# Issuing the next Q/K projection ahead of each RoPE step on TensorE

## The chip, the cores and the metric

One program runs on all 8 NeuronCores of one Trainium2 chip. Cores 0 to 3 (one die) each take four prompt sequences of 256 tokens, cores 4 to 7 (the other die) one sample sequence of 1024 tokens each, so every core has 1024 tokens. The weights are the same for all, and no core talks to another. The metric is the device time in microseconds (us) of the slowest core.

## The reference, cut to what matters

Two layers (DEPTH = 2) are run. In each, one projection of the layer-normed input gives the inputs of four mixers, and the attention mixer takes queries and keys through a rotary embedding (RoPE) on the sample path:

```python
h = layer_norm(x) * (1.0 + scale1) + shift1
proj = h @ p["w_in"]
a, s, q, k, v, cv, gates = jnp.split(proj, IN_SPLITS, axis=-1)
...
attn = latent_attention(rope_2d(q), rope_2d(k), v, k_ctx, v_ctx, p["attn_sink"])
...
def rot(xp, pos):
    ang = pos.astype(jnp.float32)[:, None] * inv[None, :]
    ...
    return jnp.concatenate([x1 * cos - x2 * sin, x2 * cos + x1 * sin], axis=-1)
...
x = layer_norm(ALPHA * x + gate1 * (merged @ p["w_out"]), p["ln1_g"], p["ln1_b"])
h = layer_norm(x) * (1.0 + scale2) + shift2
f = conv_ffn(h, p["ffn_w_up"], p["ffn_dw"], p["ffn_db"], p["ffn_w_down"])
```

There are 8 query heads and 2 key heads of 128 channels, so 10 heads per layer go through projection and RoPE.

## The kernel before

Activations lie feature-major: 128 channels on the partitions, 1024 tokens along the free dimension. A projection of one head (`proj_fm`) is 32 matmuls of 128x512: 16 slices of the 2048 input channels, for each of two halves of the tokens. It fills two neighbouring banks of PSUM. `hT` (in the buffer `hbuf`) is the layer-normed input, the weights come from `arena`.

The program is written out by hand, one list of instructions per engine in the order of the Python code. Each engine runs its list in order. A bookkeeper adds a semaphore wait where an instruction reads or writes what another engine or a DMA still holds; PSUM banks are held exclusively, so two readers of one bank also follow each other. Nothing is reordered, with one exception: a weight load (`wload`, three buffers in turn) is put into POOL's list two loads early, where the load before the last was asked for. It waits there until the last matmul that reads its buffer has ended.

The stage that the change touches stands in `build_layer`, once per layer, after the pooling mixer and ahead of the attention. For each of the ten heads (indices 0 to 7 for the queries in four weight blocks `blk` of two heads, 8 and 9 for the keys) it does:

1. TensorE: `proj_fm` into banks 0 and 1 (head even) or 2 and 3 (head odd). 32 matmuls.
2. ScalarE: copies both banks to bf16 (`qr`, two buffers). One instruction of 128x1024, which I call the copy.
3. VectorE: multiplies the banks by `cosT` into `t1` (one buffer).
4. TensorE: two matmuls of 128x512 with the constant `rotP_b` (in `cstsb`) and `qr`, into banks 4 and 5. I call them the rotation.
5. VectorE: multiplies banks 4 and 5 by `sinT` into `t2`, then adds `t1` and `t2` into `qT` or `kT`.

Then follow the loop that projects K and V token-major (256 matmuls of 128x256 over banks 0 to 3 in turn, each bank copied out by ScalarE, V also by VectorE), and the attention itself (64 steps, banks 4 to 7).

Of the kernel before, what the change touches and what calls it, by code (L numbers as in the profile page):

```python
# [14 lines left out]
KC = 16  # L15
# [228 lines left out]
def ck(n):  # L244
    if int(os.environ.get('KSTOP', '0')) == n:
        raise StopBuild()
# [296 lines left out]
def build_layer(K, P, l, env):  # L543
# [235 lines left out]
    build_s5_run(K, P, l, env)  # L779
    ck(5)  # L780
    build_mixers(K, P, l, env)
    ck(9)
    build_merge_ffn(K, P, l, env)
# [124 lines left out]
def build_mixers(K, P, l, env):  # L908
    E = types.SimpleNamespace(**env)
    A = K.A  # L910
    hT, b_h = env["_h"]
# [38 lines left out]
    for half in range(2):  # L950
        wt, wb = K.wload(E.w_in[l][:, half * 256:(half + 1) * 256], KC, 256)
        for m in range(2):
            g = half * 2 + m
            pv, pbs = K.proj_fm(wt, wb, KC, m * 128, hT, b_h, m)
# [4 lines left out]
    for g, w in enumerate((2, 4, 8, 16)):  # L959
# [7 lines left out]
        n = 272  # L967
        step = 1
        while step < w:
# [4 lines left out]
            n = n2  # L974
# [16 lines left out]
    qT, b_q = A.alloc("qT", 0, [128, 8, NT], BF16)  # L991
    kT, b_k = A.alloc("kT", 16 * KB_, [128, 2, NT], BF16)
# [46 lines left out]
    def rope(pv, pbs, dst, bdst, idx):  # L1039
        qr, bqr = A.alloc(f"qraw{idx}", 52 * KB_ + (idx % 2) * 2048, [128, NT], BF16)  # L1040
        t1, bt1 = A.alloc(f"ropt{idx}", 56 * KB_, [128, NT], F32)
        K.cp("act", qr, pv, pbs, [bqr])
        K.tt("dve", t1, pv, cosT, ALU.mult, pbs + [b_cos], [bt1])
        for tt in range(2):
            K.mm(K.bank(4 + tt), E.rotP_b, qr[:, tt * 512:(tt + 1) * 512], True, True, [E.b_rot, bqr], [K.pb[4 + tt]])
        t2, bt2 = A.alloc(f"ropu{idx}", 60 * KB_, [128, NT], F32)
        K.tt("dve", t2, K.ps_t[:, 4 * 512:6 * 512], sinT, ALU.mult, [K.pb[4], K.pb[5], b_sin], [bt2])
        K.tt("dve", dst, t1, t2, ALU.add, [bt1, bt2], [bdst])

    idx = 0  # L1050
    for blk in range(4):
        wt, wb = K.wload(E.w_in[l][:, 1024 + blk * 256:1024 + (blk + 1) * 256], KC, 256)
        for m in range(2):
            pv, pbs = K.proj_fm(wt, wb, KC, m * 128, hT, b_h, m)
            ck(711)
            rope(pv, pbs, qT[:, blk * 2 + m, :], b_q, idx)
            ck(712)
            idx += 1
    ck(72)
    wk, wkb = K.wload(E.w_in[l][:, 2048:2304], KC, 256)  # L1060
    for m in range(2):
        pv, pbs = K.proj_fm(wk, wkb, KC, m * 128, hT, b_h, m)
        rope(pv, pbs, kT[:, m, :], b_k, idx)
        idx += 1
    ck(73)
    wv, wvb = K.wload(E.w_in[l][:, 2304:2560], KC, 256)
    for tt in range(8):
# [305 lines left out]
```

How the kernel before makes its waits and increments, by code:

```python
                def body(e):  # L169
                    for waits, emit, key, inc in items:
                        if waits is None:
                            continue
                        for k, v in waits:
                            e.wait_ge(sems[k], v)
                        if emit is None:
                            continue
                        inst = emit(e)
                        inst.then_inc(sems[key], inc)
```

## Time and profile before

| what | value |
|---|---|
| time, median of 2 runs | 7087.04 us (6982.16 and 7191.92) |
| time of the profiled execution | 6603.24 us |
| span of its slowest core (1) | 6601.7 us; the eight cores 6541.4 to 6601.7 us |
| TensorE busy | 4584.0 us, 69% of the span |
| VectorE busy | 2410.9 us, 37% |
| ScalarE busy | 1317.5 us, 20% |
| GpSimd busy | 932.7 us, 14% |
| mean granted TensorE clock, by core | 0.807 to 0.811 |

The profiled execution is 483.8 us shorter than the median of the two runs. Its 1.5 us beyond the span lie around the program. "Busy" is time inside instructions; matmuls are pipelined and their ends are modelled, so a row of 32 matmuls is read best by the distance between its start and the start of the next row. The granted clock is a share of 2.4 GHz.

### The profile page before, as it was taken

The numbers are of one execution on the slowest core, as the hardware profiler recorded it, in microseconds if no ns is written. First come the engines' busy times: TensorE is split into PE (matmuls) and PEld (weight loads), VectorE is DVE, ScalarE is ACT, GpSimd is POOL, SyncE is SP. The second block draws the span as 40 slices with busy tenths as digits, with TensorE's granted clock in tenths as the row PEclk, the third lists the DMA queues.
The fourth block names the chain that finished last, engine by engine and source line by source line (L and its number), as shares of the span: only waits on it lengthen the run. The fifth ranks groups of instructions, "written<-read, shape, count | busy, mean of one in ns | idle before, by whom it ended". The sixth has DMA issues, their size and how long they took to land.

```text
span 6601.7 us, 68154 instructions; the slowest of 8 cores (6541.4 to 6601.7 us)
## 1 busy us (share of the span) xinstructions
PE 4584.0 (69%) x25320; PEld 2307.8 (35%) x25320; DVE 2410.9 (37%) x3763; ACT 1317.5 (20%) x1463; POOL 932.7 (14%) x772
## 2 busy tenths in 40 slices
PE   1113377549999368888994032765799984999995
PEld 1012234534444133333441021335444431444443
DVE  0565523212222533333114866242222225555304
ACT  0200211311112311111113111113211123222112
POOL 0201000002221221111111000000022212111111
PEclk6555688559999679999996565985799996999997
DMA  9527324057888399999883001340377872777883
GB/s 168 66 27 97 37 44 72 1 61 73 77 77 113 80 104 113 112 113 115 101 98 78 10 7 11 46 63 1 34 76 75 77 115 61 77 77 77 89 103 80
DMA packets 1271957, 479.52 MB, mean 73 GB/s; under 512 B 1005520, under 2 KB 1250896, under 8 KB 1269328
## 3 DMA queue, kind: packets, MB, share of 16 engines
q0 software_dynamic: 1236256, 379.43, 56.4%
q1 hardware_dynamic: 35376, 95.73, 4.1%
q8 instruction: 207, 3.39, 0.2%
q14 instruction: 118, 0.97, 0.1%
HBM read 808.09 MB, written 46.40 MB: 129 GB/s over the span
## 4 chain that ended last, share of the span: by engine, by line
PE 61%; DVE 16%; DMA 10%; issue 6%; ACT 5%; POOL 1%; DVEq 1%; ACTq 0%; SPq 0%; POOLq 0%
PE ps L312 61%; DVE arena L290 12%; DMA arena<-ffn_w_up 4%; ACT arena L287 3%; DMA arena<-w_ada 3%; DMA arena<-w_in 1%; DVE arena L305 1%; ACT arena L303 1%; DVE arena L299 1%; POOL arena L290 1%; DMA arena<-x 1%; DVEq L174 1%; PE ps L315 1%; DMA arena<-cache_v_c 1%; DVE arena L294 0%
## 5 line engine op out<-in xcount | busy, mean ns | idle before, releaser
L312 PE MATMUL ps<-hbuf,arena 128*128 128x512 bf16 x11136 | 2509.9, 387 | 175.1 <-ACT hbuf L287 53.9
L312 PE MATMUL ps<-arena 128*128 128x512 bf16 (+1 forms) x8064 | 1563.7, 360 | 730.1 <-DVE arena L305 363.3
L312 PEld LDWEIGHTS ps<-hbuf,arena 128*128 128x128 bf16 x11136 | 1100.6, 99 | 1542.5 <-issue 290.1
L312 PEld LDWEIGHTS ps<-arena 128*128 128x128 bf16 x8064 | 791.2, 110 | 1472.1 <-issue 810.5
L290 DVE TENSOR_TENSOR arena<-arena 128x64 f32<-128x64 f32 (+8 forms) x1890 | 1105.7, 603 | 463.6 <-ACT arena L287 327.0
L287 ACT ACTIVATE arena<-ps,cstsb 128x1024 f32<-128x1024 f32 (+3 forms) x384 | 346.4, 902 | 1959.0 <-PE ps L312 1958.4
L299 DVE SCALAR_TENSOR_TENSOR arena<-ps,cstsb,arena 128x1020 f32<-128x1020 f32 x352 | 450.5, 1280 | 776.9 <-ACT arena L287 711.8
L290 DVE TENSOR_TENSOR arena<-ps,arena 128x1024 f32<-128x1024 f32 (+3 forms) x368 | 269.7, 737 | 1212.7 <-PE ps L312 874.5
L287 ACT ACTIVATE arena<-ps 128x1024 bf16<-128x1024 f32 (+3 forms) x298 | 284.2, 954 | 1289.5 <-PE ps L312 1289.4
L312 PE MATMUL ps<-arena,cstsb 128*128 128x128 bf16 (+1 forms) x1352 | 282.6, 371 | 235.1 <-DVE arena L305 202.2
L312 PE MATMUL ps<-cstsb,arena 128*128 128x1 bf16 x3072 | 93.5, 164 | 484.4 <-DMA arena<-w_ada 285.1
L138 POOL DMA_DIRECT2D arena<-ffn_w_up x176 | 201.0, 1142 | 1080.8 <-PE ps L312 1050.7
L315 PE MATMUL ps<-cstsb,arena 128*128 128x128 bf16 (+2 forms) x544 | 80.3, 316 | 374.1 <-DVE arena L290 211.9
L138 POOL DMA_DIRECT2D arena<-w_in x164 | 188.3, 1148 | 999.5 <-PE ps L312 994.9
L287 ACT ACTIVATE arena<-arena 128x128 f32<-128x128 f32 (+5 forms) x362 | 266.1, 738 | 267.5 <-PE ps L312 160.2
L312 PEld LDWEIGHTS ps<-arena,cstsb 128*128 128x128 bf16 x1352 | 147.0, 135 | 343.2 <-issue 324.6
L290 POOL TENSOR_TENSOR arena<-arena 128x1024 f32<-128x1024 f32 x64 | 180.2, 2815 | 611.6 <-DVE arena L290 606.9
L312 PEld LDWEIGHTS ps<-cstsb,arena 128*128 128x128 bf16 x3072 | 89.9, 101 | 502.6 <-issue 497.1
L138 POOL DMA_DIRECT2D arena<-w_ada x96 | 109.8, 1144 | 997.3 <-PE ps L312 996.5
L303 ACT ACTIVATE arena<-ps 64x512 f32<-64x512 f32 (+7 forms) x158 | 113.9, 721 | 678.1 <-PE ps L315 324.0
L315 PEld LDWEIGHTS ps<-cstsb,arena 128*128 128x128 bf16 (+2 forms) x544 | 64.8, 152 | 390.7 <-issue 389.5
L299 DVE SCALAR_TENSOR_TENSOR arena<-hbuf,arena 128x1024 f32<-128x1024 f32 x24 | 29.4, 1226 | 433.8 <-ACT arena L287 433.8
(65 smaller groups left out, 1412.8 us busy)
## 6 DMA issues: line engine op xcount, KB each, us to landing
arena<-w_ada POOLq DMA_DIRECT2D x96, 1024.0 KB, 15.4
arena<-ffn_w_up POOLq DMA_DIRECT2D x176, 512.0 KB, 7.0
arena<-w_in POOLq DMA_DIRECT2D x144, 512.0 KB, 6.7
arena<-ffn_w_down POOLq DMA_DIRECT2D x64, 704.0 KB, 10.6
xstash<-arena SPq DMA_DIRECT2D x64, 512.0 KB, 2.7
arena<-w_in POOLq DMA_DIRECT2D x20, 1024.0 KB, 9.4
arena<-xstash SPq DMA_DIRECT2D x32, 512.0 KB, 5.9
arena<-w_out POOLq DMA_DIRECT2D x32, 512.0 KB, 7.0
```

What stands on the lines that cost most here:

```text
L138: return e.dma_start(out=out, in_=in_, **kw)
L174: e.wait_ge(sems[k], v)
L287: self.P.op("act", lambda e: e.activation(out=out, in_=in_, func=func, **kw), reads, writes)
L290: self.P.op(eng, lambda e: e.tensor_tensor(out=out, in0=a, in1=b, op=op), reads, writes)
L299: self.P.op("dve", lambda e: e.scalar_tensor_tensor(out=out, in0=in0, scalar=scalar, in1=in1, op0=op0, op1=op1), reads, writes)
L303: self.P.op("act", lambda e: e.activation(out=out, in_=in_, func=AF.Identity), reads, writes)
L305: self.P.op(eng, lambda e: e.tensor_copy(out=out, in_=in_), reads, writes)
L312: self.P.op("pe", lambda e: e.matmul(out, lhsT=lhsT, rhs=rhs, start=start, stop=stop), reads, writes)
L315: self.P.op("pe", lambda e: e.transpose(out, in_, ident), reads, writes)
```

## The change

The ten heads become a list of jobs, and a function `rp_proj(n)` issues the projection of head n (with its weight load where the block is new). The projection of head 0 is issued first. Then, for each n, the projection of head n+1 is issued, and behind it the copy, the rotation and the three VectorE operations of head n. The pair of PSUM banks is that of before (n % 2), as are `rope`, the number of instructions, their shapes and the weight loads.

```diff
-    idx = 0
-    for blk in range(4):
-        wt, wb = K.wload(E.w_in[l][:, 1024 + blk * 256:1024 + (blk + 1) * 256], KC, 256)
-        for m in range(2):
-            pv, pbs = K.proj_fm(wt, wb, KC, m * 128, hT, b_h, m)
-            rope(pv, pbs, qT[:, blk * 2 + m, :], b_q, idx)
...
-    wk, wkb = K.wload(E.w_in[l][:, 2048:2304], KC, 256)
-    for m in range(2):
-        pv, pbs = K.proj_fm(wk, wkb, KC, m * 128, hT, b_h, m)
-        rope(pv, pbs, kT[:, m, :], b_k, idx)
...
+    def rp_proj(n):
+        kind, blk, m = jobs[n]
...
+        wt, wb = wts[key]
+        return K.proj_fm(wt, wb, KC, m * 128, hT, b_h, n % 2)
+
+    nxt = rp_proj(0)
+    for n, (kind, blk, m) in enumerate(jobs):
+        pv, pbs = nxt
+        if n + 1 < len(jobs):
+            nxt = rp_proj(n + 1)
+        if kind == "q":
+            rope(pv, pbs, qT[:, blk * 2 + m, :], b_q, n)
+        else:
+            rope(pv, pbs, kT[:, m, :], b_k, n)
+    wk, wkb = wts[("k", 0)]
```

Only TensorE's list changes its order. Its beginning, in layer 0, stands in the kernel before as follows, with what each row waits for (`ps<-hbuf,arena` is a projection, `ps<-arena,cstsb` a rotation, `d_w_1` the load of a weight buffer, `d_pool_1` that of the constant).

```order
L312 MATMUL ps<-hbuf,arena 128x512 [waits d_w_0,act]
L312 MATMUL ps<-hbuf,arena 128x512 x31
L312 MATMUL ps<-arena,cstsb 128x512 [waits d_pool_1,act]
L312 MATMUL ps<-arena,cstsb 128x512 [waits dve]
L312 MATMUL ps<-hbuf,arena 128x512 x32
L312 MATMUL ps<-arena,cstsb 128x512 [waits act,dve]
L312 MATMUL ps<-arena,cstsb 128x512
```

In the changed kernel the same place reads:

```order
L312 MATMUL ps<-hbuf,arena 128x512 [waits d_w_0,act]
L312 MATMUL ps<-hbuf,arena 128x512 x31
L312 MATMUL ps<-hbuf,arena 128x512 [waits act]
L312 MATMUL ps<-hbuf,arena 128x512 x31
L312 MATMUL ps<-arena,cstsb 128x512 [waits d_pool_1,act]
L312 MATMUL ps<-arena,cstsb 128x512 [waits dve]
L312 MATMUL ps<-hbuf,arena 128x512 [waits d_w_1,dve]
L312 MATMUL ps<-hbuf,arena 128x512 x31
L312 MATMUL ps<-arena,cstsb 128x512 [waits act,dve]
L312 MATMUL ps<-arena,cstsb 128x512
```

The rotation of head 0 has moved behind the projection of head 1, and every projection from head 2 on now waits for VectorE by name (for the reading of its own banks, two heads back).

The end of the stage, where the K and V loop (`ps<-arena,hbuf`) begins, has these TensorE rows in the changed kernel.

```order
L312 MATMUL ps<-hbuf,arena 128x512 [waits dve]
L312 MATMUL ps<-hbuf,arena 128x512 x31
L312 MATMUL ps<-arena,cstsb 128x512 [waits act,dve]
L312 MATMUL ps<-arena,cstsb 128x512
L312 MATMUL ps<-arena,cstsb 128x512 [waits act,dve]
L312 MATMUL ps<-arena,cstsb 128x512
L312 MATMUL ps<-arena,hbuf 128x256 x16
L312 MATMUL ps<-arena,hbuf 128x256 [waits d_w_2]
```

Two rotations, of heads 8 and 9, now stand side by side with nothing between them; in the kernel before each stood behind its own projection.

The lists of VectorE, ScalarE, GpSimd and SyncE have the same operations in the same order as before; of their waits only VectorE's lose one name in some rows.

## Rows read from the trace of the kernel before

**Rows 1.** The page, part 4: the chain that ended last, by engine.

```profile
PE 61%; DVE 16%; DMA 10%; issue 6%; ACT 5%; POOL 1%; DVEq 1%; ACTq 0%; SPq 0%; POOLq 0%
```

**Rows 2.** Busy time by stretch, core 1: first line names the columns.

```profile
core 1: us, PE busy (x) PEld busy (x) DVE busy (x) ACT busy (x) POOL busy (x), PEclk, DMA share, GB/s
1016.00:1107.60 91.60, 77.26 (x348) 33.78 (x349) 33.17 (x29) 10.85 (x12) 4.58 (x4) 0.98 0.44 58
1107.60:1136.00 28.40, 28.40 (x265) 25.49 (x264) 6.05 (x10) 5.83 (x16) 1.14 (x1) 1.00 0.21 71
1136.00:1390.00 254.00, 149.15 (x1312) 134.27 (x1309) 57.91 (x126) 101.20 (x189) 1.14 (x1) 0.51 0.07 10
```

**Rows 3.** Timeline, TensorE, layer 0: start, length, what, [idle before <-releaser].

```profile
1017.06 8.54 PE L312 MATMUL ps<-hbuf,arena 128*128 128x512 bf16 x32
1026.87 0.59 PE L312 MATMUL ps<-arena,cstsb 128*128 128x512 bf16 x2 [1.26 <-ACT arena L303]
1027.30 7.07 PE L312 MATMUL ps<-hbuf,arena 128*128 128x512 bf16 x32
1035.74 0.59 PE L312 MATMUL ps<-arena,cstsb 128*128 128x512 bf16 x2 [1.38 <-ACT arena L303]
1036.17 7.07 PE L312 MATMUL ps<-hbuf,arena 128*128 128x512 bf16 x32
1044.67 0.59 PE L312 MATMUL ps<-arena,cstsb 128*128 128x512 bf16 x2 [1.43 <-ACT arena L303]
1045.10 7.07 PE L312 MATMUL ps<-hbuf,arena 128*128 128x512 bf16 x32
...
1107.61 28.11 PE L312 MATMUL ps<-arena,hbuf 128*128 128x256 bf16 x256
```

**Rows 4.** Timeline, ScalarE and VectorE, head 1, layer 0.

```profile
1034.47 1.02 ACT L303 ACTIVATE arena<-ps 128x1024 bf16<-128x1024 f32 x1 [7.74 <-PE ps L312]
...
1035.66 2.36 DVE L290 TENSOR_TENSOR arena<-ps,arena 128x1024 f32<-128x1024 f32 x2 [5.15 <-ACT arena L303]
...
1038.12 1.23 DVE L290 TENSOR_TENSOR arena<-arena 128x1024 bf16<-128x1024 f32 x1
```

**Rows 5.** Who waited for whom from 1017 to 1107.6: total us, times, longest.

```profile
PE ps L312 <- ACT arena L303: 14.1, 10, 1.4
```

**Rows 6.** Timeline, TensorE, the merge in layer 0, where no row waits.

```profile
1470.73 7.07 PE L312 MATMUL ps<-hbuf,arena 128*128 128x512 bf16 x32
1477.63 1.89 PE L312 MATMUL ps<-arena 128*128 128x512 bf16 x8
```

**Rows 7.** Timeline, TensorE, the same stage in layer 1.

```profile
4329.03 8.03 PE L312 MATMUL ps<-hbuf,arena 128*128 128x512 bf16 x32
4338.32 0.59 PE L312 MATMUL ps<-arena,cstsb 128*128 128x512 bf16 x2 [1.26 <-ACT arena L303]
...
4419.06 28.11 PE L312 MATMUL ps<-arena,hbuf 128*128 128x256 bf16 x256
```

**Rows 8.** Timeline, POOL: issues of the weight loads in this stage.

```profile
1014.46 1.16 POOL L138 DMA_DIRECT2D arena<-w_in  x1 [0.22 <-issue]
1034.94 1.15 POOL L138 DMA_DIRECT2D arena<-w_in  x1 [19.32 <-PE ps L312]
1052.72 1.15 POOL L138 DMA_DIRECT2D arena<-w_in  x1 [16.63 <-PE ps L312]
1070.58 1.14 POOL L138 DMA_DIRECT2D arena<-w_in  x1 [16.71 <-PE ps L312]
```

**Rows 9.** DMA issues from 985 to 1140: count, KB each, median us to landing.

```profile
arena<-w_in POOLq DMA_DIRECT2D x4, 1024.0 KB, 9.1
```

**Rows 10.** Busy time by stretch, columns of rows 2: first core 1, then core 4.

```profile
1600.00:2000.00 400.00, 398.20 (x1846) 180.18 (x1844) 94.33 (x77) 56.70 (x55) 84.99 (x88) 1.00 0.80 76
...
1600.00:2000.00 400.00, 398.15 (x1842) 179.47 (x1840) 94.32 (x77) 55.66 (x54) 84.32 (x87) 1.00 0.80 76
```

**Rows 11.** Spans: the median of the cores of each die.

```profile
die 0 (median of its cores): 6587.7 us, clock 0.810
die 1 (median of its cores): 6576.8 us, clock 0.811
```

More of the change, by code:

```diff
@@ L1048, in rope @@
         K.tt("dve", dst, t1, t2, ALU.add, [bt1, bt2], [bdst])
-    idx = 0
+    jobs = []
     for blk in range(4):
-        wt, wb = K.wload(E.w_in[l][:, 1024 + blk * 256:1024 + (blk + 1) * 256], KC, 256)
         for m in range(2):
-            pv, pbs = K.proj_fm(wt, wb, KC, m * 128, hT, b_h, m)
-            ck(711)
-            rope(pv, pbs, qT[:, blk * 2 + m, :], b_q, idx)
-            ck(712)
-            idx += 1
-    ck(72)
-    wk, wkb = K.wload(E.w_in[l][:, 2048:2304], KC, 256)
-    for m in range(2):
-        pv, pbs = K.proj_fm(wk, wkb, KC, m * 128, hT, b_h, m)
-        rope(pv, pbs, kT[:, m, :], b_k, idx)
-        idx += 1
+            jobs.append(("q", blk, m))
+    for m in range(2):
+        jobs.append(("k", 0, m))
+    wts = {}
+    def rp_proj(n):
+        kind, blk, m = jobs[n]
+        key = (kind, blk)
+        if key not in wts:
+            if kind == "q":
+                wts[key] = K.wload(E.w_in[l][:, 1024 + blk * 256:1024 + (blk + 1) * 256], KC, 256)
+            else:
+                wts[key] = K.wload(E.w_in[l][:, 2048:2304], KC, 256)
+        wt, wb = wts[key]
[5 more added lines that the diff above has]
+            nxt = rp_proj(n + 1)
+        if kind == "q":
+            rope(pv, pbs, qT[:, blk * 2 + m, :], b_q, n)
+        else:
+            rope(pv, pbs, kT[:, m, :], b_k, n)
+    ck(72)
+    wk, wkb = wts[("k", 0)]
     ck(73)
```

## The prediction

> **What bounds the kernel now.** I read the chain that ended last first: TensorE makes 61% of it, VectorE 16%, DMA 10% [rows 1]. No engine is the limit throughout, so a change is worth what it takes from the chain in its own stage. The stage of the ten heads is short: in layer 0 it runs from the start of the first projection at 1017.06 us to the start of the K and V loop at 1107.61, 90.55 us [rows 3]; in layer 1 from 4329.03 to 4419.06, 90.03 us [rows 7]. Together that is 180.6 us, 2.7% of the 6603.24 us of the profiled execution. Nothing done there can bring more than what TensorE does not need of it.
>
> In the stage the timeline of TensorE shows one pattern ten times: 32 matmuls, a wait of 1.26 to 1.43 us released by ScalarE, two matmuls, and the next 32 [rows 3]. The table of waits sums it to 14.1 us in ten waits [rows 5]. VectorE is busy 33.17 of 91.60 us and ScalarE 10.85 [rows 2], so TensorE and its wait for the copy set the pace. After the stage TensorE runs the K and V loop without a pause (28.40 of 28.40 us), and the attention behind it leaves TensorE idle for much of its time, at a granted clock of 0.51, the lower of its two levels, 1.2 GHz [rows 2]. Neither is touched.
>
> **The gain for one head.** What TensorE needs for a head is read from starts. In the merge, where nothing waits, 32 matmuls take 1477.63 - 1470.73 = 6.90 us from their start to the next row's [rows 6]. A rotation takes 1036.17 - 1035.74 = 0.43 us [rows 3]. So a head without a wait costs 7.33 us. Now it costs 1045.10 - 1036.17 = 8.93 us [rows 3]. The difference is 1.60 us: the 1.43 us that the row shows as idle, and 0.17 us in which the last matmul drains.
>
> In the changed order the rotation of head n stands behind the projection of head n+1. The copy of head n takes 1.02 us and starts 0.10 us after the projection's end (1034.37 to 1034.47) [rows 3, 4], while the projection now ahead of the rotation takes 6.90 us. So the wait goes for heads 0 to 8. The row of head 2 (8.93 us) stands for those of heads 2 to 8; heads 0 and 1 lose less:
>
> - head 0: 1027.30 - 1017.06 = 10.24 us now. Of these 8.54 - 0.17 + 0.43 = 8.80 stay (the first projection runs slower than the others, 8.54 against 7.07 us, and I leave it so). Gain 1.44 us.
> - head 1: 1036.17 - 1027.30 = 8.87 us, gain 1.54 us.
> - heads 2 to 8: 7 x 1.60 = 11.20 us.
>
> Sum 14.18 us per layer.
>
> **What the end of the stage gives back.** Head 9 has no projection behind it. Its rotation still waits for its copy, and now also for VectorE, which must first have read banks 4 and 5 of head 8. Let P be the end of projection 9. The rotation of head 8 ends at P - 0.17 + 0.59 = P + 0.42. VectorE's `t2` starts about 0.10 later (I take the 0.10 us above) and takes 2.36 / 2 = 1.18 us [rows 4], so it ends at P + 1.70. Rotation 9 starts about 0.25 later, the distance of the copy's end (1034.47 + 1.02) to the rotation's start (1035.74): P + 1.95. Before it was P + 1.43, so 0.52 us are lost; but the 0.43 us of rotation 8 now lie inside that wait, so the net loss is about 0.1 us. The layer gains 14.1 us, the two layers 28.2 us.
>
> **What is late next.** I looked for waits that could take the place of the one removed.
>
> - *The banks.* Projection n+2 writes the pair that the copy and `t1` of head n read. `t1` of head n now stands on VectorE behind `t2` and the sum of head n-1, and these wait for rotation n-1, which has moved behind projection n. From P, the end of projection n: `t2` ends at P + 1.70, the sum (1.23 us, [rows 4]) at P + 3.0, `t1` at P + 4.3. Projection n+2 begins at P + 6.90 + 2 x 0.43 - 0.17 = P + 7.6. The margin is 3.3 us. VectorE has 3.6 us of work in each 7.33 us.
> - *The K and V loop* writes bank 0 first, then 1, and needs bank 2, which `t1` of head 9 frees at P + 4.3, only after two groups of 16 matmuls. 28.11 / 256 = 0.11 us each [rows 3] makes 3.5 us, from a start at P + 2.4: P + 5.9. The margin is 1.6 us.
> - *Weights.* POOL issues a load when the last matmul on its buffer has ended, at 1034.94, 1052.72 and 1070.58 [rows 8], and it lands 9.1 us later [rows 9]. Block 3 takes the buffer of block 0: issued after projection 1, needed by projection 6, four heads or 29.3 us later. The load of V (issued after projection 5, needed after head 9) has as much. The load of block 2 is issued at 1014.46, behind the cache loads, and lands at about 1023.6; projection 4 now starts near 1017.06 + 8.37 + 3 x 6.90 + 3 x 0.43 = 1047.4. No DMA is late.
> - *ScalarE's copy* runs beside matmuls now instead of beside an idle TensorE. The banks differ, and I cost this at nothing. The first VectorE operations were beside matmuls already.
>
> **The stages behind.** They start 14.1 us (layer 0) and 28.2 us (layer 1) earlier with the same instructions and the same prefetch depth of two loads. Where they are bound by DMA they issue those DMAs earlier too, so I let the gain pass to the end in full: 6603.24 - 28.2 = 6575.0 us, or 0.43% less. The two runs shown have a median of 7087.04 us, 483.8 us above the profiled execution, and no row tells why. The waits removed are few and short, and a run that is longer for another reason holds them too; so I carry the difference over: 7087.04 - 28.2 = 7058.8, 7059 us. If what lengthens those runs is absent from the next, the number to compare is 6575.
>
> **The rivals.**
>
> 1. *A wait takes the place of the one removed.* Most likely on VectorE, by the banks as above. If `t2`, sum and `t1` were so slow beside the matmuls that `t1` ended 1.6 us after the next use of its banks, all would be given back; that takes 3.3 + 1.6 = 4.9 us on top of 3.6. Nothing in the rows points to it. The time is then that of before, 7087 (6603 in the profiled execution). Half the gain would give 7073. Chance 0.05.
> 2. *Slower: TensorE without pauses is granted less clock.* The projections and rotations of a layer are 10 x 7.33 = 73.3 us at full clock, and 14.1 us are gained. The rival decides when the granted clock of the stage falls below 73.3 / (73.3 + 14.1) = 0.84. At the lower level that a row shows, 0.51 [rows 2], the stage takes 70 us more per layer: 2 x (70 - 14.1) = +112 us, 7199; with the K and V loop, 28.11 us [rows 3], at that level as well, +166 us, over 2%. Against it: the merge keeps TensorE busy for 398.20 of 400 us at a granted clock of 1.00 on core 1, and core 4, on the other die, does the same at the same time [rows 10]. Denser work than that the change does not make. Chance 0.03. The Trainium skill (TensorE: Matmul & The Clock Gate, "Seeing it yourself") says that a peak-current limiter takes a die to 13/16 of its clock once three of its cores run dense matmuls. By its figure the stage would take 17 us more per layer, and the change would end 6 us slower than before; the merge rows do not agree with it in this execution, and whether it acts in the longer runs no row shows.
> 3. *The gain is given back later.* The stages behind meet other stretches of DMA, or another core of the chip bounds the time: the dies' medians differ by 10.9 us [rows 11], the slowest core is one that could change. I put at most half of the gain at stake: 7073. Chance 0.10.
> 4. *What sets the longer runs moves more than the change does.* The two runs lie 3% apart (6982.16 to 7191.92). The change is the same 28 us, but the time measured lies anywhere between the profiled execution's 6575 and the highest run. Chance 0.20 that it decides which number is seen.
>
> My forecast, 28 us less at the conditions of the runs shown, has 0.62.
>
> **How the numbers follow.** 7059 us is the forecast. Its own range is the half spread of the two runs, 105 us, to either side: 6954 to 7164. For 8 in 10 it must take in the conditions of the profiled execution: 6575 less 15 us (about the difference of the dies, and the 0.1 us that I subtracted) gives the low end, 6560. The high end is the highest run with nothing gained, 7190. A measurement of this kernel can tell about 2% from no change, 141 us. The forecast and rivals 1 and 3 lie far inside. Faster by over 2% comes from rival 4 alone, 0.07; slower by over 2% from rival 2 at its worst (0.01) and rival 4 (0.03), 0.04; the rest, 0.89, is within 2%.
>
> **What would show each step.** In the timeline of TensorE the projections stand 7.33 us apart, the first two back to back, and no rotation but the last waits for ScalarE or VectorE; the last waits about 1.9 us. The waits of TensorE for ScalarE in the stage fall from 14.1 us to under 2. The stage takes about 76.5 us (layer 0) and 76.0 us (layer 1) at a granted clock near 1.00, and the K and V loop stays at 28.1 us. I am wrong if a projection row shows a wait for VectorE or DMA, if 512-wide matmuls stand further apart than 0.216 us, or if the stages behind, measured from the K and V loop's start to the end, take over 5 us more than before.

## The result and the profile after

| what | before | changed |
|---|---|---|
| median of all executions | 6603.13 us (13 executions, 6588.44 to 7191.92) | 6942.46 us (14 executions, 6556.11 to 7137.16) |
| ratio, undisturbed executions | | 0.9968, 95% interval 0.9952 to 0.9984 |
| the same in us, of 6603 | | 21 us less (11 to 32) |

In about half of the executions of either kernel some cores ran at a lower granted clock and took 2 to 9% longer, so the ratio compares only the executions without it (I call these undisturbed); the two medians can't be compared with each other. The profiled execution of the changed kernel (6960.78 us) is one with it, and to compare stages I use those of its rows that lie in stretches at full clock.

The first stage of the ten heads is such a stretch on core 6. Its TensorE rows (timeline; start, length, what, idle before and releaser) answer to [rows 3]:

```profile
1007.63 1.01 PE L315 MATMUL ps<-cstsb,arena 128*128 128x128 bf16 x8 [24.14 <-DMA arena<-cache_k_c]
1008.44 15.84 PE L312 MATMUL ps<-hbuf,arena 128*128 128x512 bf16 x63
1024.11 0.59 PE L312 MATMUL ps<-arena,cstsb 128*128 128x512 bf16 x2
1024.54 7.07 PE L312 MATMUL ps<-hbuf,arena 128*128 128x512 bf16 x31
1031.45 0.59 PE L312 MATMUL ps<-arena,cstsb 128*128 128x512 bf16 x2
1031.88 7.07 PE L312 MATMUL ps<-hbuf,arena 128*128 128x512 bf16 x32
...
1082.82 0.59 PE L312 MATMUL ps<-arena,cstsb 128*128 128x512 bf16 x2
1084.89 0.59 PE L312 MATMUL ps<-arena,cstsb 128*128 128x512 bf16 x2 [1.48 <-DVE arena L290]
1085.32 28.11 PE L312 MATMUL ps<-arena,hbuf 128*128 128x256 bf16 x256
```

The first two projections run as one row. From then on a head takes 1031.88 - 1024.54 = 7.34 us against 8.93 before, and no rotation waits but the last. (x31 instead of x32 is a missing record.) The stage takes 1085.32 - 1008.44 = 76.88 us, against 90.55 us in [rows 3]. Layer 1 of this execution does not serve: there the clock was lower on this core. In the profile of the changed kernel with zero data (below), where all cores kept their clock, the stage takes 76.5 to 77.5 us in layer 0 and 76.0 to 77.6 in layer 1 over the eight cores, against 90.0 to 91.5 and 90.0 to 91.1 in the profile before: between the medians of the cores 13.7 and 13.6 us less.

### The profile page after: what moved, and what is told of

Its sections match the earlier page's. It is cut to its first block, busy times and chain, and to the rows that moved or that the text cites. A ratio compares the mean times of both kernels' runs of the same rounds, so it can differ in the third digit from the quotient of the medians.

```text
span 6959.1 us, 67790 instructions; the slowest of 8 cores (6785.2 to 6959.1 us)
## 1 busy us (share of the span) xinstructions
PE 4953.9 (71%) x24956; PEld 2410.6 (35%) x25320; DVE 2410.4 (35%) x3763; ACT 1317.7 (19%) x1463; POOL 934.1 (13%) x772
## 4 chain that ended last, share of the span: by engine, by line
PE 63%; DVE 15%; DMA 9%; issue 6%; ACT 4%; POOL 1%; DVEq 1%; ACTq 0%; SPq 0%; POOLq 0%
PE ps L312 63%; DVE arena L290 12%; DMA arena<-ffn_w_up 4%; ACT arena L287 3%; DMA arena<-w_ada 3%; DVE arena L305 1%; DMA arena<-w_in 1%; DVE arena L299 1%; POOL arena L290 1%; ACT arena L303 1%; PE ps L315 1%; DMA arena<-x 1%; DVEq L174 1%; DMA arena<-cache_v_c 0%; DVE arena L294 0%
## 5 line engine op out<-in xcount | busy, mean ns | idle before, releaser
L312 PE MATMUL ps<-hbuf,arena 128*128 128x512 bf16 x10890 | 2720.4, 412 | 230.9 <-DMA arena<-ffn_w_up 80.6
L312 PE MATMUL ps<-arena 128*128 128x512 bf16 (+1 forms) x7957 | 1710.7, 383 | 739.2 <-DVE arena L305 363.5
L312 PEld LDWEIGHTS ps<-hbuf,arena 128*128 128x128 bf16 x11136 | 1155.7, 104 | 1754.1 <-issue 1089.8
L312 PEld LDWEIGHTS ps<-arena 128*128 128x128 bf16 x8064 | 828.0, 115 | 1591.7 <-issue 1323.4
L287 ACT ACTIVATE arena<-ps,cstsb 128x1024 f32<-128x1024 f32 (+3 forms) x384 | 346.4, 902 | 2167.0 <-PE ps L312 2166.4
L287 ACT ACTIVATE arena<-ps 128x1024 bf16<-128x1024 f32 (+3 forms) x298 | 284.2, 954 | 1406.9 <-PE ps L312 1406.9
L287 ACT ACTIVATE arena<-arena 128x128 f32<-128x128 f32 (+5 forms) x362 | 266.2, 738 | 264.2 <-PE ps L312 157.4
L303 ACT ACTIVATE arena<-ps 64x512 f32<-64x512 f32 (+7 forms) x158 | 113.9, 721 | 676.3 <-PE ps L315 328.8
```

The costliest lines, as they stand in the source:

```text
L287: self.P.op("act", lambda e: e.activation(out=out, in_=in_, func=func, **kw), reads, writes)
L303: self.P.op("act", lambda e: e.activation(out=out, in_=in_, func=AF.Identity), reads, writes)
L312: self.P.op("pe", lambda e: e.matmul(out, lhsT=lhsT, rhs=rhs, start=start, stop=stop), reads, writes)
```

## The experiments

The kernels whose names begin with `e_` ran on one chip, `z_before`, `z_after`, `z_tr_later` and `z_ahead2` on a second, and the others on a third, each time in turn with the kernel before. Kernels whose names begin with `z_`, and `e_zero`, have zero data.

**The changed kernel again (`e_after`).**

> The changed kernel itself, for its gain against the kernel before. Theory A (the removed waits pass to the end): 14.1 us less per layer in the stage of the ten heads, 28 us in all, a ratio of 0.9957. Theory B (part is given back behind the stage): the stage gives the same 28 us, but the time from the start of the K and V loop of layer 0 to the end grows by 5 us or more apart from layer 1's stage, and the ratio is nearer to 1 (the measured 0.9968 would be 21 us).

Of eight executions one was undisturbed, 6594.43 us. The kernel before had five on this chip from 6616.31 to 6648.52, with a median of 6618.45. That is about 24 us, from a single execution, and no interval. It does not decide between the theories.

**Zero data (`e_zero`).** The edit to the changed kernel:

```diff
+    K.ts("dve", E.mod[:, 0:16], E.mod[:, 0:16], 0.0, None, ALU.mult, ...)
-    K.ts("dve", E.s1p, E.mod[:, 16:32], 1.0, None, ALU.add, ...)
+    K.ts("dve", E.s1p, E.mod[:, 16:32], 0.0, None, ALU.mult, ...)
...
+    K.ts("dve", E.mod[:, 48:64], E.mod[:, 48:64], 0.0, None, ALU.mult, ...)
-    K.ts("dve", E.s2p, E.mod[:, 64:80], 1.0, None, ALU.add, ...)
+    K.ts("dve", E.s2p, E.mod[:, 64:80], 0.0, None, ALU.mult, ...)
```

> The changed kernel with the scale and shift of both adaLN modulations multiplied by zero, so that the inputs of the w_in and ffn_w_up projections are all zeros; instructions and waits are otherwise the same (four tiny VectorE operations more). It asks what lengthens the executions of 6900 to 7190 us. Theory C (a limit on current takes the clock of a die down to 0.81 under dense matmuls, and depends on the data): no execution is long, all lie near 6570 us, and no stretch shows a granted clock of 0.81. Theory D (it depends on the schedule or on the chip alone, not on the data): about half of the executions of this kernel lie above 6900 us too.

The kernel leaves out scale and shift, so its outputs are not those of the reference; apart from the four small VectorE operations its instructions are the same.

All nine executions lie between 6577.20 and 6600.14 us, in turn with executions of the kernel before of which nine of fourteen lay above 6700. With the later kernels of this kind there are 69 executions, and none is more than 1.1% above its kernel's fastest. Theory D falls, and C stands as far as the dependence on data goes; what limits the clock no run shows. The clock of the merge (the output projection that follows the mixers) shows the difference. This is the busy time by stretch in the profile of the changed kernel, core 4 (TensorE's granted clock is the third number from the end):

```profile
1500.00:1900.00 400.00, 400.00 (x1525) 165.75 (x1524) 77.17 (x63) 48.44 (x47) 69.97 (x73) 0.81 0.65 63
```

and this, in the same execution, core 6, which is on the same die:

```profile
1500.00:1900.00 400.00, 397.01 (x1809) 179.92 (x1845) 94.31 (x77) 56.69 (x55) 85.05 (x88) 1.00 0.82 76
```

With zero data all eight cores show 1.00 in this stretch; core 6:

```profile
1500.00:1900.00 400.00, 395.80 (x1805) 179.76 (x1840) 93.11 (x76) 56.68 (x55) 84.33 (x88) 1.00 0.81 76
```

TensorE is busy nearly throughout in all three, but it gets through 1524 weight loads in 400 us in the first row and 1840 in the third.

**Before and changed, both with zero data (`z_before`, `z_after`).** Here every execution can be compared.

> The kernel before with all-zero inputs to the w_in and ffn_w_up projections (scale and shift of both modulations times zero). If zero data keep the clock up whatever the schedule, all its executions lie close together; it is the base for the other kernels with zero data on this chip. Theory C expects no execution over 1% above its fastest; theory D expects about half of them to be long.

> The changed kernel with zero data, against the kernel before with zero data on the same chip. Theory A (nothing given back): 28 us less. Theory B (part is given back behind the stage): 21 us or less, with the difference visible in the stretches behind the stages.

`z_before`: median 6623.49 us of 12 executions (6613.22 to 6672.97). `z_after`: 6593.49 us of 12 (6583.44 to 6605.52). The difference is 30.0 us; resampling the executions gives a 95% interval of 23 to 39 us. That is what theory A expected; theory B's 21 us lie outside the interval, so if anything was given back it is at most about 5 us. From the end of the pooling matmuls to the start of the K and V loop, the median of the eight cores falls from 115.7 to 101.5 us in layer 0 and from 115.7 to 102.1 us in layer 1, together 27.9 us. From the K and V loop of layer 1 to the end it is 2189.4 us before (cores from 2179 to 2212) and 2181.3 after (2179 to 2187); the profiled execution of `z_before` is the longest of its twelve. The stretch between (K and V loop of layer 0 to the pooling of layer 1), which holds loads that TensorE waits for, ranges over cores from 3198 to 3239 us before and 3192 to 3243 us after: single executions can't show whether a few microseconds were given back there.

**The copy made twice, in the old and the new order (`z_copy2_before`, `z_copy2_after`).** This prices the removed wait by itself.

```diff
         K.cp("act", qr, pv, pbs, [bqr])
+        K.cp("act", qr, pv, pbs, [bqr])
```

> The kernel before (zero data) with ScalarE's copy of each head made twice. It prices the copy in the old order. Theory A (the copy stands on TensorE's path): each head's wait grows by the copy's 1.02 us and about 0.1 us, 1.1 us for 20 heads, 22 us more than the kernel before with zero data, and TensorE's wait per head reads about 2.5 us.

> The changed kernel (zero data) with the same second copy. Theory A: it lies beside the next projection for heads 0 to 8 and costs nothing there; head 9 waits 2.5 us instead of 1.5 at most, so 0 to 2 us more than the changed kernel with zero data. Rival (the copy still gates TensorE in some way, by the banks or by VectorE behind it): some us to 22 us more.

In the old order nearly every rotation waits 2.49 us instead of 1.43. TensorE on core 3:

```profile
1041.74 0.59 PE L312 MATMUL ps<-arena,cstsb 128*128 128x512 bf16 x2 [2.49 <-ACT arena L303]
1042.17 7.07 PE L312 MATMUL ps<-hbuf,arena 128*128 128x512 bf16 x32
1051.74 1.01 PE L312 MATMUL ps<-arena,cstsb 128*128 128x512 bf16 x2 [2.49 <-ACT arena L303]
1052.54 8.17 PE L312 MATMUL ps<-hbuf,arena 128*128 128x512 bf16 x32
1063.21 0.59 PE L312 MATMUL ps<-arena,cstsb 128*128 128x512 bf16 x2 [2.49 <-ACT arena L303]
```

In the new order the heads stay 7.34 us apart, and only the last rotation shows it (core 1):

```profile
1074.19 0.59 PE L312 MATMUL ps<-arena,cstsb 128*128 128x512 bf16 x2
1074.62 7.07 PE L312 MATMUL ps<-hbuf,arena 128*128 128x512 bf16 x32
1081.53 0.59 PE L312 MATMUL ps<-arena,cstsb 128*128 128x512 bf16 x2
1084.18 0.59 PE L312 MATMUL ps<-arena,cstsb 128*128 128x512 bf16 x2 [2.06 <-ACT arena L303]
```

The stretch from the pooling to the K and V loop in layer 0 grows by 13.4 us (115.7 to 129.1) in the old order and by 0.6 us (101.5 to 102.1) in the new; in layer 1 by 13.5 and 0.2 us. Against the kernel before the times are 1.0033 (1.0018 to 1.0048) and 0.9951 (0.9925 to 0.9977); `z_before` had 0.9982 and `z_after` 0.9947 on another chip. So a microsecond more of copy per head costs 13 us per layer in one order and under 1 us in the other. The copy was on TensorE's path, and the change takes it off. The old order lost nearly 3 us per layer more than ten times 1.06 us; the rows at 1051.74 and 1052.54 show where: one rotation takes 1.01 us instead of 0.59 and the projection behind it 8.17 instead of 7.07, at a granted clock of 0.84 from 1051.7 to 1061 us, with 0.98 and 1.00 in the stretches on either side.

**More work on VectorE (`z_dve2`, `z_dve4`).** These look for the point at which VectorE becomes too slow.

```diff
         K.tt("dve", dst, t1, t2, ALU.add, [bt1, bt2], [bdst])
+        for _ in range(2):      # 4 in the other kernel
+            K.tt("dve", dst, t1, t2, ALU.add, [bt1, bt2], [bdst])
```

> The changed kernel (zero data) with the last VectorE sum of each head repeated twice more (about 1.3 us each). It tests the margin of 3.3 us that the prediction gave VectorE. Theory A: 2.7 us lie within the margin, the rows of the projections stay 7.33 us apart, no projection waits for VectorE; only the end of the stage grows. Rival (the margin is smaller than worked out): projections wait for VectorE.

> As before with four more sums per head, 5.3 us. It is beyond the margin, and VectorE has 3.6 + 5.3 = 8.9 us of work per head against 7.33 of TensorE. Theory A: VectorE becomes the bound, the projections stand about 9.0 us apart and wait for VectorE about 1.6 us each, which is all that the change brought; if they still stand 7.33 us apart, the bound by the banks is read wrongly.

With two sums more, TensorE on core 7 shows no wait and the same distance, 7.34 us:

```profile
1067.43 7.07 PE L312 MATMUL ps<-hbuf,arena 128*128 128x512 bf16 x32
1074.34 0.59 PE L312 MATMUL ps<-arena,cstsb 128*128 128x512 bf16 x2
1074.77 7.07 PE L312 MATMUL ps<-hbuf,arena 128*128 128x512 bf16 x32
```

With four, core 6:

```profile
1058.29 7.07 PE L312 MATMUL ps<-hbuf,arena 128*128 128x512 bf16 x32 [1.61 <-DVE arena L290]
1065.19 0.59 PE L312 MATMUL ps<-arena,cstsb 128*128 128x512 bf16 x2
1067.39 7.07 PE L312 MATMUL ps<-hbuf,arena 128*128 128x512 bf16 x31 [1.61 <-DVE arena L290]
```

The heads stand 9.10 us apart and from the fourth on nearly each projection waits 1.61 us for VectorE, about what the change had removed. The single executions took 6570.73 and 6607.90 us. So rival 1 exists at its price, and lies beyond 2.7 us and within 5.3 us of added VectorE work. But the experiment does not show that the banks set its onset. VectorE on the same core, with four sums more, has no pause left:

```profile
1056.92 2.35 DVE L290 TENSOR_TENSOR arena<-ps,arena 128x1024 f32<-128x1024 f32 x2
1059.38 6.54 DVE L290 TENSOR_TENSOR arena<-arena 128x1024 bf16<-128x1024 f32 x5
1066.02 2.36 DVE L290 TENSOR_TENSOR arena<-ps,arena 128x1024 f32<-128x1024 f32 x2
```

Its own work is 9.10 us a head (1066.02 - 1056.92), so it sets the pace whatever the banks do. The margin by the banks is read from `z_after` instead, core 7, where projections start at 1005.12 (and end 7.07 us later), 1012.45 and 1019.79:

```profile
1012.72 1.23 DVE L290 TENSOR_TENSOR arena<-ps,arena 128x1024 f32<-128x1024 f32 x1 [3.45 <-PE ps L312]
1014.05 1.23 DVE L290 TENSOR_TENSOR arena<-arena 128x1024 bf16<-128x1024 f32 x1
1015.38 1.23 DVE L290 TENSOR_TENSOR arena<-ps,arena 128x1024 f32<-128x1024 f32 x1
```

The first row is `t2` of the head before, the third `t1` of the head whose projection began at 1005.12. It ends at 1016.61, 3.2 us ahead of the next use of its banks at 1019.79; the prediction had 3.3. VectorE is idle for 3.45 us a head, so both limits would be met with about the same addition, and no run separates them.

**What still waits in the stage: the cached keys (`e_tr_later`, `z_tr_later`).** TensorE stood 24.14 us ahead of the stage, for the DMA of the cached keys that eight transposes need, while, as this edit shows, the weights and inputs of the first projections were there.

```diff
-    for kvh in range(2):   # ahead of the heads, banks 4 and 5
-        ... K.tr(...); K.evac(ckT[:, kvh, :], ...)
...
     for n, (kind, blk, m) in enumerate(jobs):
...
+        if n == 0:         # behind rope(0), banks 6 and 7
+            for kvh in range(2):
+                ... K.tr(...); K.evac(ckT[:, kvh, :], ...)
```

> The changed kernel with one more step: the eight transposes of the cached keys stand behind the first rotation instead of ahead of the first projection, in banks 6 and 7. TensorE waited 24.1 us there for the cached keys. Theory A (TensorE's in-order list is what costs in this stretch): the projections of heads 0 and 1, about 15 us, run inside that wait, and the time falls by about 15 us per layer, 30 us, against the changed kernel: ratio to the kernel before 0.991. Rival (the tables of cosine and sine, which VectorE and ScalarE finish at about the same time as the cached keys land, hold everything back): TensorE only waits later, for the banks of head 0, and less than 5 us per layer is gained.

> Transposes of the cached keys behind the first rotation, zero data. The trace of the run with true data showed the stage from the first transposes' place to the K and V loop shortened as the theory had it; expected: 30 us less than the changed kernel with zero data, 58 us less than the kernel before with zero data. Rival (given back later): under 20 us.

With true data five of six executions were disturbed, and in the sixth (6630.09 us) cores 0 and 1 had a mean granted clock of 0.80 against 0.81 on the others, so there is no ratio. With zero data: 6570.96 us, median of 12, 22.5 us less than `z_after` (8 to 33) and 52.5 us less than `z_before` (39 to 63). Core 7, TensorE and then ScalarE (the pooling matmuls end at 986.65):

```profile
986.86 14.54 PE L312 MATMUL ps<-hbuf,arena 128*128 128x512 bf16 x64 [0.20 <-ACT arena L287]
1012.29 1.01 PE L312 MATMUL ps<-arena,cstsb 128*128 128x512 bf16 x2 [10.89 <-ACT arena L303]
1013.09 1.06 PE L315 MATMUL ps<-cstsb,arena 128*128 128x128 bf16 x8
1013.95 7.76 PE L312 MATMUL ps<-hbuf,arena 128*128 128x512 bf16 x32
...
1010.17 1.06 ACT L287 ACTIVATE arena<-arena 128x1024 f32<-128x1024 f32 x1 [5.45 <-DVE arena L290]
1011.14 1.00 ACT L303 ACTIVATE arena<-ps 128x1024 bf16<-128x1024 f32 x1
```

Both projections run inside the old wait. TensorE then waits 10.89 us for the copy of head 0 (L303), which stands on ScalarE behind the last of the sine and cosine tables (L287). The stretch falls from 101.5 to 88.8 us in layer 0 and from 102.1 to 89.0 in layer 1, 12.7 and 13.1 instead of the 15 I expected. Most of the rest is that the first rotation starts 25.6 us behind the pooling, about 2 us later than the keys came (in `z_after` TensorE waited 23.5 us for them in layer 0, median of the cores); another 0.7 us is the third projection, 7.76 instead of 7.07 us. The theory holds; my rival was right in that the tables come next. The 30 us that I expected lie inside the interval, as does the rival's 20.

**Two heads ahead (`e_ahead2`, `z_ahead2`).** Three pairs of banks; three projections ahead of the transposes; the first two groups of the K and V loop between the last rotations.

```diff
-        return K.proj_fm(wt, wb, KC, m * 128, hT, b_h, n % 2)
+        return K.proj_fm(wt, wb, KC, m * 128, hT, b_h, (0, 1, 3)[n % 3])
...
+        if n + 2 < len(jobs):
+            pend.append(rp_proj(n + 2))
+        pv, pbs = pend.pop(0)
+        if n == 0:
+            ... # the eight transposes and their copies
+        if n == len(jobs) - 2:
+            kv_mm(0, 0, wk, wkb)
+        if n == len(jobs) - 1:
+            kv_mm(0, 1, wv, wvb)
```

> The changed kernel with the projections two heads ahead, in three pairs of banks (0/1, 2/3, 6/7), the transposes of the cached keys behind the first three projections, and the first two groups of the K and V loop ahead of the last two rotations. Theory A: three projections run inside the 24 us of waiting and the waits at the end of the stage (1.5 us) go: about 20 us less per layer than the changed kernel, 40 us, ratio to the kernel before 0.990. Rival (cosine and sine tables, as for the kernel with later transposes): under 8 us per layer.

> Two heads ahead, transposes behind the first three projections, two K and V groups ahead of the last rotations, zero data: 40 us less than the changed kernel with zero data. Rival: the same as the kernel with later transposes (30 us), if the third projection only moves the wait for the banks of head 0.

With true data four of eight executions kept their clock, 6559.44 to 6570.53 us: a ratio to the kernel before of 0.9908 (0.9872 to 0.9945), about 60 us less. With zero data: 6566.60 us, 56.9 us less than `z_before` (48 to 69), 27 us less than `z_after` (17 to 38). It beats both kernels, and not clearly the one with later transposes (4 us apart). I had expected 40 us over the changed kernel. From the end of the pooling to the end of the K and V loop, which takes in the two groups moved, the median of the cores is 129.6 us in layer 0 and 130.2 in layer 1 for the changed kernel, 116.9 and 117.1 with later transposes, 116.0 and 116.1 here: 27.7 us less than the changed kernel and 1.9 less than with later transposes, as the times say. Core 2, which has the longest of these stretches in layer 0 (119.0 us), shows what took the rest:

```profile
984.77 21.43 PE L312 MATMUL ps<-hbuf,arena 128*128 128x512 bf16 x96 [0.20 <-ACT arena L287]
1011.97 1.01 PE L315 MATMUL ps<-cstsb,arena 128*128 128x128 bf16 x8 [5.77 <-DMA arena<-cache_k_c]
1014.31 1.01 PE L312 MATMUL ps<-arena,cstsb 128*128 128x512 bf16 x2 [1.33 <-ACT arena L303]
1015.63 9.23 PE L312 MATMUL ps<-hbuf,arena 128*128 128x512 bf16 x32 [0.32 <-DVE arena L290]
...
1074.60 0.59 PE L312 MATMUL ps<-arena,cstsb 128*128 128x512 bf16 x2 [1.34 <-DVE arena L290]
1077.26 26.28 PE L312 MATMUL ps<-arena,hbuf 128*128 128x256 bf16 x224 [2.07 <-DVE arena L290]
```

The third projection does run inside the wait. But then come 7.4 us of waits in three pieces (3.7 to 7.4 over the cores), a projection at a lower clock (9.23 us; granted clock 0.74 from 1014 to 1025.5), and 3.4 us of waits for VectorE at the end, on every core.

## Why the prediction was right and where it was wrong

**Right: the stage.** The gain per head (1.60 us forecast; 8.93 - 7.34 = 1.59 measured), the stage (76.5 us forecast, 76.88 measured in layer 0), no wait but the last, and the last one: forecast from the start of rotation 8 to that of rotation 9 P - 0.17 to P + 1.95, 2.12 us; measured 1084.89 - 1082.82 = 2.07, released by VectorE as said. (The row calls 1.48 us of it idle where I had announced 1.9; that was the distance from the projection's end, and the row subtracts the rotation between.)

**Right: the whole, as a difference.** 28.2 us forecast, 21 us (11 to 32) measured with true data, 30 us (23 to 39) with zero data. The stages behind did not take it back to an extent that these runs can show. Half the gain, rival 3, is outside the second interval and inside the first.

**Right: the neighbours.** The margin on VectorE (3.3 us worked out, 3.2 read in `z_after`), and that no weight load is late: no projection row of the stage names a DMA.

**Wrong: the number, 7059 us.** The step that failed is the last of "The stages behind", where I carried the difference over to the median of the two runs shown. The working gave 6575.0 us from the profiled execution, and the six undisturbed executions of the changed kernel lie from 6556.11 to 6589.43, with a median of 6573.87. Both runs that I saw of before were long ones, and what I took for the conditions of measurement was one of two kinds of execution: of 13 of the kernel before, seven lie from 6588.44 to 6603.13. The forecast was 6.9% above the median of the 13, 6603.13 us, on the wrong side of no change. I had the two rows that should have warned me: a profiled execution 379 and 589 us below the two runs, and two runs that differ by 210 us where the eight cores of the profile differ by 60. A base with two values does not have a median to carry a gain to. Rival 4 named it, but only as a matter of the range. The range, 6560 to 7190 us, took in 21 of the 22 executions of the changed kernel, of either kind, and could not have told a right working from a wrong one.

**Rival 2, the clock.** I gave a chance of 0.03 that TensorE without pauses is granted less clock, and set beside it the Trainium skill's peak-current limiter (TensorE: Matmul & The Clock Gate, "Seeing it yourself"). On the cores of the changed kernel's profile that kept their clock there (0, 1, 6 and 7) the stage in layer 0 takes 76.1 to 77.0 us. On the other four it takes 91.9 to 92.8, at a granted clock of 0.81, the value that the page gives. Core 3:

```profile
1023.72 0.70 PE L312 MATMUL ps<-arena,cstsb 128*128 128x512 bf16 x2
1024.24 8.57 PE L312 MATMUL ps<-hbuf,arena 128*128 128x512 bf16 x32
1032.64 0.70 PE L312 MATMUL ps<-arena,cstsb 128*128 128x512 bf16 x2
1033.17 8.57 PE L312 MATMUL ps<-hbuf,arena 128*128 128x512 bf16 x32
```

A head takes 8.93 us there, as long as before with its wait at full clock. But the kernel before has such executions too: 43 of 71 over all groups of runs, the changed kernel 15 of 22, two heads ahead 4 of 8. Whether the denser order makes them a little more frequent these counts can't tell; I leave that open. They do tell that it is not what brings them about. The estimate that the prediction made from the page, 6 us slower than before, compares a changed kernel at 13/16 with a kernel before at full clock; no trace of the kernel before at 0.81 is there to compare like with like.

## What to carry to other kernels

On an engine that runs its list in order, a short wait for another engine inside a loop is worth the wait plus the end of the last matmul for each turn (here 1.43 + 0.17 us), and putting independent work between producer and consumer recovers all of it as long as the other engines' chain per turn fits: check that by the buffer that is freed last and by the other engine's work in one turn of this stage (here 3.2 and 3.45 us to spare), not by its busy share over the whole span. Before carrying a gain to an absolute time, ask whether the runs shown and the profiled execution are of one kind. And where a stage is preceded by an engine's wait for an input that its first work doesn't need, move that consumer: here it gave 22.5 us (8 to 33) on top of this change's 30 (23 to 39).

## What the runs showed of the hardware

- The granted TensorE clock has a third value beside the two levels: 0.81 over 400 us of dense matmuls on some cores in some executions (row of core 4 above), with 128x512 matmuls 8.40 / 32 = 0.2625 us apart instead of 0.216. The eight mean clocks of an execution near 0.81 are something else, an average over stretches at 1.00 and at the lower level. One die can be hit alone: in one execution of the changed kernel cores 0 to 3 took 7052.7 to 7135.6 us at a mean clock of 0.72 to 0.73, cores 4 to 7 6473.6 to 6571.4 us at 0.81 to 0.82. The rule of the Trainium skill named above (a die at 13/16 of its clock with three cores busy, not with zero data) agrees in the value and in the data: none of 69 executions with zero inputs to the large projections was long. Two kinds of row do not fit it as it stands. In the profile before, the same dense work kept a clock of 1.00 on both dies, on the two cores of [rows 10] and on the other six alike. And in the profile of the changed kernel the cores of one die differ in the same stage: cores 4 and 5 at 0.81, 6 and 7 at 1.00; 2 and 3 at 0.85, 0 and 1 at 1.00 (1500 to 1900 us). Each core's time is counted from its own first instruction, so these rows can't tell whether the limit met two cores at a time or whether the pairs ran the stage at different moments.
- Longer waits went with stretches at a lower clock. With the copy made twice in the old order the rotations stand behind waits of 2.38 to 2.78 us, and once or twice in each layer, on each of the eight cores, a rotation took 1.01 us and the projection behind it about 8.2, some 1.5 us in all. With waits of 1.43 us, in the profiles of `before` and `z_before`, no head after the first shows that.
- Zero data are a tool for comparing schedules on 8 cores: executions of `z_after` lie within 22 us of each other and those of `z_before` within 60, and the interval of the difference came from 12 executions each without leaving one out. They must be used on both sides of a comparison, and what they say holds for full clock only.
